# Early pages, a new order of the projection jobs, and the rotary half as a permutation on TensorE, in an eight-core decoder trunk

## The chip, the cores and the metric

The kernel runs on 8 cores of one Trainium2 chip, as one program with each core's own data. Time is device microseconds of the slowest core. Three runs of the kernel before took 375.91, 343.02 and 341.83 us, median 343.02. Nothing is exchanged between cores: each recomputes the keys and values of the whole 512-token prompt and keeps 64 prompt rows and one sample sequence of 4 tokens for itself, so it works on 68 rows of its own.

## The reference

One layer of a hybrid decoder, one step, with `SEQ` 512, `D_MODEL` 1024, 8 heads of 64 in each of two attention branches, 1024 past tokens, and a SwiGLU of 2816:

```
h  = RMSNorm(x);  z = h @ w_in      # q,k,v of FoX | forget logits | q,k,v of DSW | two gates
A  = forgetting attention (FoX): logit q.k/8 + sum of log sigmoid(f), causal;
     sample rows read 8 pages of 128 past tokens through page_table
B  = dilated window attention (DSW) with rotary on q and k; sample rows read a window state
m  = sigmoid(g_fox) * (A @ w_o_fox) + sigmoid(g_dsw) * (B @ w_o_dsw)
x  = x + m @ w_out;   x = x + SwiGLU(RMSNorm(x))
rope: x1, x2 = halves of a head; [x1*cos - x2*sin, x2*cos + x1*sin]
```

Outputs are y, the new keys, values and forget logs, and the two window buffers moved on by 4 tokens (1020 old rows copied to the new buffer).

## The kernel before

Everything is fp32. A product of the prompt's keys and values is made in three passes of rounded parts (weight rounded x input rounded, weight rest x input rounded, weight rounded x input rest). ScalarE rounds a weight unit (`round_w`, L476) and VectorE makes its rest in the unit's own place (`rest_w`, L657).

Weights come in units of 1 MB (`unit_place0` to `15`). Units 0 to 19 are eight blocks of `w_in`: keys (KF), queries (QF), values (VF) of FoX, first gate (GA), keys (KDW), queries (QDW), values (VDW) of DSW and second gate (GB). Then come WO (4 units), WX = `w_out` (4), FF (24) and DN = `w_down` (11). The first 28 go through a ring of eight places in turn (L176). SyncE (SP) issues all of them in one written order, and before each it waits until the unit that had the place is used (L318). The two copies of the window buffers, `win_k` (L390) and `win_v` (L393), stand between weight units on the same queue.

TensorE (PE) works through a list of `JOBS` (L281): `k` is one 128-feature block of keys for all tokens (L936, 48 products), with its head mean of squares after it (`mean`, L906), `q` the own queries (`narrow`, L861), `v` a tile of 128 tokens of values (L992), `vg` and `vt` the sample's own values, `f`, `ft`, `c` the forget logits and their cumulative sum (L1035, L1037), `g` the first gate (`rows_p` L913 for prompt rows, `rows_s` L919 for sample rows). A job takes one of two pairs of banks and so waits for the copy out of the job two before it (`main_used`). ScalarE copies jobs out in the same order, and makes the head rstd with two table functions, Ln and Exp (L499, L501).

For the DSW keys and query VectorE applies rotary (`norm`, L685): four multiplies of 32 partitions each (L702) bring the other half of each head to its place and multiply it with sin, then come times cos, the sum, and times rstd.

After the jobs come the eight head-pair steps of prompt attention (scores L880, L882; probabilities turned L1069; output L1088), between whose steps the second gate's products are spread as filler (`gate_b`, L1054). Then come the sample's FoX scores over the pages (L1099, L1101), its DSW scores (L1109), their transposes and outputs, the output projections of the branches, and the merge (L811). GpSimd (POOL) gathers the eight FoX pages by indirect DMA (L453) once the last value job has freed the room of x, in which they lie. Transfers of `w_out` and SwiGLU weights follow as places come free; the rest of the program is the merge, `w_out`, and SwiGLU in three steps and eleven down units.

## Time and profile before

| | before |
|---|---|
| median of 3 runs | 343.02 us |
| the profiled execution, its own time | 340.78 us |
| its span, slowest core (3) | 338.9 us |
| spans of the cores | 335.3 to 338.9 us |
| mean granted clock of the cores | 0.970 to 0.980 |
| PE busy | 301.7 us (89%) |
| VectorE, ScalarE, POOL busy | 99.1, 114.0, 24.8 us |
| moved by DMA | 80.81 MB, mean 238 GB/s |

The stages of core 3, from the chain of waits: first keys from 28 us, values from 66, first gate from 91, second keys from 103, second values from 141, attention from 166, merge from 231, SwiGLU from 244, down products from 310, end at 338.9. A slice of the page is 8.47 us long. Busy shares are means over stages; which wait ends last is read in the chain. A granted clock of 1.00 means TensorE at the higher of its two levels, 2.4 GHz, and 0.50 would be 1.2 GHz throughout.

### The profile page before, as it was taken

What the parts mean: (1) busy time and instruction counts of PE and PEld (TensorE: products, weight loads), DVE (VectorE), ACT (ScalarE), POOL (GpSimd) and SP (SyncE); (2) the same over time, 40 slices, a digit from 0 to 9 for tenths busy, and PEclk for the clock granted to TensorE, in tenths of its full rate; (3) what the DMA queues carried; (4) which work ended last, traced back from release to release, by engine and by line L of the source; (5) the groups of instructions that cost most, each with busy time, mean ns of one, the idle gap of its engine ahead of it and who ended that gap; (6) DMA issues with size and microseconds to landing.
All of it is one profiled execution on the core that took longest, in us unless ns stands there. A gap on an engine that the chain in (4) does not pass through costs nothing.

```text
span 338.9 us, 6749 instructions; the slowest of 8 cores (335.3 to 338.9 us)
## 1 busy us (share of the span) xinstructions
PE 301.7 (89%) x3033; PEld 195.8 (58%) x3033; DVE 99.1 (29%) x171; ACT 114.0 (34%) x178; POOL 24.8 (7%) x47
## 2 busy tenths in 40 slices
PE   0498997499999999599969999999999999999686
PEld 0298977278649996378623653533433343447686
DVE  0796116510041487850110632112300200202000
ACT  2756778431412377842102641330220200101000
POOL 3134100010000000001271000000000000000000
PEclk9999999989999999899987999999999999999999
DMA  6999947930057706790299999999999999999911
GB/s 146 318 334 328 324 139 231 268 123 2 19 228 229 271 0 223 183 332 8 27 173 294 320 339 345 335 341 336 329 345 317 314 319 288 318 348 314 343 47 37
DMA packets 14240, 80.81 MB, mean 238 GB/s; under 512 B 2774, under 2 KB 3222, under 8 KB 6978
## 3 DMA queue, kind: packets, MB, share of 16 engines
q1 hardware_dynamic: 11314, 75.19, 68.8%
q0 software_dynamic: 1184, 4.23, 4.6%
q10 hardware_dynamic: 1712, 0.94, 1.8%
q8 instruction: 24, 0.39, 0.5%
q14 instruction: 6, 0.05, 0.1%
HBM read 79.52 MB, written 5.02 MB: 249 GB/s over the span
## 4 chain that ended last, share of the span: by engine, by line
PE 81%; DVE 7%; ACT 4%; issue 4%; DMA 4%; SPq 0%; ACTq 0%; DVEq 0%
PE psum L913 20%; PE psum L992 14%; PE psum L919 12%; PE psum L936 12%; PE psum L861 9%; DMA unit_place<-win 4%; PE psum L880 2%; DVE w_rest L657 2%; PE psum L906 2%; ACT w_rounded L476 2%; PE psum L1088 1%; PE psum L1069 1%; PE psum L1153 1%; PE psum L1004 1%; PE psum L1131 1%
## 5 line engine op out<-in xcount | busy, mean ns | idle before, releaser
L913 PE MATMUL psum<-unit_place,normed 128*64 128x512 f32 (+1 forms) x192 | 40.4, 563 | 0.0
L657 DVE TENSOR_TENSOR w_rest<-unit_place,w_rounded 128x2048 fp32r<-128x2048 f32 x8 | 18.3, 2290 | 28.0 <-ACT w_rounded L476 28.0
L861 PE MATMUL psum<-hidden,unit_place 128*64 128x68 f32 x704 | 21.8, 223 | 4.2 <-issue 4.2
L913 PEld LDWEIGHTS psum<-unit_place,normed 128*64 128x64 f32 x192 | 12.9, 136 | 21.7 <-issue 21.7
L992 PE MATMUL psum<-w_rounded,x_rounded 128*128 128x512 f32 x64 | 18.6, 438 | 6.5 <-ACT logf_abs L528 3.6
L861 PEld LDWEIGHTS psum<-hidden,unit_place 128*64 128x64 f32 x704 | 21.2, 137 | 4.9 <-issue 4.9
L919 PE MATMUL psum<-unit_place,normed 128*32 128x256 f32 x352 | 23.2, 382 | 0.0
L936 PE MATMUL psum<-x_rounded,w_rounded 128*128 128x258 f32 x128 | 19.3, 307 | 1.9 <-ACT w_rounded L476 1.9
L919 PEld LDWEIGHTS psum<-unit_place,normed 128*32 128x32 f32 x352 | 11.1, 109 | 15.2 <-issue 8.9
L936 PEld LDWEIGHTS psum<-x_rounded,w_rounded 128*128 128x128 f32 x128 | 17.7, 206 | 3.6 <-ACT w_rounded L476 3.1
L992 PEld LDWEIGHTS psum<-w_rounded,x_rounded 128*128 128x128 f32 x64 | 13.0, 206 | 11.4 <-ACT logf_abs L528 4.5
L848 DVE SCALAR_TENSOR_TENSOR ffn_rows<-psum,rstd,ffn_rows 128x512 f32<-128x512 f32 (+1 forms) x3 | 2.1, 706 | 58.9 <-ACT ffn_rows L632 58.9
L936 PE MATMUL psum<-x_rounded,w_rest 128*128 128x258 f32 x128 | 17.1, 284 | 0.9 <-DVE w_rest L657 0.9
L992 PE MATMUL psum<-w_rest,x_rounded 128*128 128x512 f32 x64 | 17.3, 415 | 0.0
L520 ACT ACTIVATE values<-psum,x_rstd_by_token 128x512 f32<-128x512 f32 x8 | 5.5, 688 | 34.7 <-PE psum L992 34.7
L936 PE MATMUL psum<-x_rest,w_rounded 128*128 128x258 f32 x128 | 17.1, 283 | 0.0
L936 PEld LDWEIGHTS psum<-x_rounded,w_rest 128*128 128x128 f32 x128 | 16.1, 189 | 1.1 <-DVE w_rest L657 1.1
L913 PE MATMUL psum<-unit_place,x_own_normed 128*64 128x512 f32 x64 | 16.2, 635 | 0.4 <-ACT values L520 0.4
L992 PE MATMUL psum<-w_rounded,x_rest 128*128 128x512 f32 x64 | 16.2, 395 | 0.0
L936 PEld LDWEIGHTS psum<-x_rest,w_rounded 128*128 128x128 f32 x128 | 16.1, 189 | 0.0
L476 ACT CAST w_rounded<-unit_place 128x2048 fp32r<-128x2048 f32 x8 | 15.1, 1898 | 2.7 <-DMA unit_place<-win 2.7
L992 PEld LDWEIGHTS psum<-w_rest,x_rounded 128*128 128x128 f32 x64 | 13.2, 206 | 3.3
(257 smaller groups left out, 401.7 us busy)
## 6 DMA issues: line engine op xcount, KB each, us to landing
unit_place<-win SPq DMA_DIRECT2D x20, 1024.0 KB, 12.2
unit_place<-ff SPq DMA_DIRECT2D x16, 1024.0 KB, 21.2
unit_place<-dn SPq DMA_DIRECT2D x11, 1024.0 KB, 26.4
unit_place<-ff SPq DMA_DIRECT2D x8, 768.0 KB, 23.6
unit_place<-wo SPq DMA_DIRECT2D x4, 1024.0 KB, 12.8
unit_place<-wx SPq DMA_DIRECT2D x4, 1024.0 KB, 16.7
x_whole<-x SPq DMA_DIRECT2D x4, 516.0 KB, 11.4
win_k<-sk SPq DMA_DIRECT2D x1, 2040.0 KB, 18.8
```

What stands on the lines that cost most here:

```text
L476: nc.scalar.copy(wh[:, q % 2], ring_raw[place_of(n)]).then_inc(wh_ok, 1)
L520: nc.scalar.activation(vr[:, br, t], bank[b], ACT.Copy, scale=rxT[:, t:t + 1]).then_inc(main_used, 1)
L657: V.tensor_tensor(ring_rest[s], ring_raw[s], wh[:, q % 2].bitcast(f32), ALU.subtract).then_inc(wl_ok, 1)
L861: i = mm(out[g:g + 64], w_[:, g:g + 64], x_, start=start, stop=stop, **kw)
L880: i = mm(score_bank(n), QB[:, n], kT[:, n, 0:TP], start=True, stop=(n >= NP))
L906: i = mm(bank[4 + hf][:, 0:n], headw, sq[r % 2][:, hf * HN:hf * HN + n], start=True, stop=True)
L913: i = mm(out[64 * h:64 * h + 64, 0:n], x_[:, 0:OWN], w_[:, n * h:n * h + n], start=first, stop=last)
L919: i = mm(out[32 * j:32 * j + 32, 0:256], x_[:, S0:OW], w_[:, 256 * j:256 * j + 256], start=first, stop=last, skip_group_check=True)
L936: i = mm(bank[bank_of(j) + hf][:, 0:HN], w_part((KF, KDW)[br], k)[a][:, m * 128:m * 128 + 128], xpart[e][:, k, hf * HN:hf * HN + HN], star ...
L992: i = mm(bank[b], xpart[e][:, k, t * 128:t * 128 + 128], w_part(blk[br], k)[a], start=(n == 0 and k == 0), stop=(n == 2 and k == KT - 1))
L1004: i = mm(bank[b][g:g + 32], xo[:, k, S0:OW], w_whole(n0 + k // 4, k % 4), start=(k < 4), stop=(k >= 4), skip_group_check=True)
L1069: i = nc.tensor.transpose(bank[3 + m % 2][:, c * 128:c * 128 + 128], P[m % 3][:, c * 128:c * 128 + 128], ident)
```

## The change

The blocks of `w_in` are reordered so that the second gate (GB) comes fifth, and a table gives the places of the ring. The gate becomes the job `("g", 1)` right after `c`, followed by DSW's q; then the DSW keys and values. The page gather starts as soon as the second gate's products are done, into ring places 2 to 5 that GB held, with the last page in a room shared with two tiles of DSW values. The sample's FoX cumulative sum, scores, transposes and output stand between and right behind the second value tiles. Both gates' sigmoids are taken straight from PSUM. The first two tiles of each value block are computed half by half of the weights. The branch products of FoX stand between the DSW sample steps. `win_v` is issued after unit 13, and the second half of WO, the late constants and WX wait for the FoX sample product (`so_ps`). In `mean`, each DSW key and query also gets a product of a 128x128 permutation with the raw keys, into banks 6 and 7, and one VectorE multiply with sin reads it from PSUM.

```diff
-KF, QF, VF, GA, KDW, QDW, VDW, GB = range(8)
+KF, QF, VF, GA, GB, QDW, KDW, VDW = range(8)
...
+PLACES = list(range(8)) + [0, 1, 2, 3, 4, 5, 6, 7, 0, 1, 6, 7] + [0, 1, 6, 7, 2, 3, 4, 5]
+FF_PLACES = [14, 15, 8, 9, 10, 11, 12, 13, 0, 1, 6, 7, 2, 3, 4, 5]
...
-                [("k", i) for i in range(4, 8)] + [("vg", 1), ("q", 1), ("vt", 1)] + V_TILES[1])
+        JOBS = ([("k", i) for i in range(4)] + [("vg", 0), ("q", 0), ("r",), ("f",), ("vt", 0)] + V_TILES[0] + [("ft",), ("g", 0), ("c",), ("g", 1), ("q", 1)] +
+                [("k", i) for i in range(4, 8)] + [("vg", 1)] + V_TILES[1][0:2] + [("vt", 1)] + V_TILES[1][2:])
...
-            for n in range(RING + 4, U_WO + 2):
+            unit(12)
+            unit(13)
+            sp.dma_start(win_v, sv[DS:PAST]).then_inc(win_stored, 16)
+            for n in range(14, U_WO + 2):
                 unit(n)
-            sp.dma_start(win_v, sv[DS:PAST]).then_inc(win_stored, 16)
             wait_block_used(sp, VDW)
-            sp.wait_ge(cache_in[NPG // 2 - 1], 16)
             sp.dma_start(dkT, dk).then_inc(dsw_in, 16)
-            for c in range(NDW):
+            for c in range(3):
+                sp.dma_start(dvr[c], dv[c]).then_inc(dsw_in, 16)
+            sp.wait_ge(so_ps, 1)
+            for c in range(3, NDW):
                 sp.dma_start(dvr[c], dv[c]).then_inc(dsw_in, 16)
             sp.wait_ge(qk_ok, NNORM)
+            for n in range(U_WO + 2, U_WX):
+                unit(n)
             sp.dma_start(lt, late).then_inc(late_in, 16)
...
-            wait_block_used(pool, VDW)
+            wait_block_used(pool, GB)
             for n in range(NPG):
-                pool.indirect_dma_start(out=cache[:, n, :], out_offset=None, in_=table,
+                pool.indirect_dma_start(out=page[n], out_offset=None, in_=table,
...
-                    nc.scalar.copy(zp[:, 0], bank[b])
-                    nc.scalar.copy(zs[:, 0], bank[b + 1][:, 0:256]).then_inc(main_used, 1)
-                if job[0] == "q":
-                    round_w(4 * job[1] + 3)
...
+                    nc.scalar.activation(zp[:, job[1]], bank[b], ACT.Sigmoid)
+                    nc.scalar.activation(zs[:, job[1]], bank[b + 1][:, 0:256], ACT.Sigmoid).then_inc(main_used, 1)
+                if job == ("k", 7):
+                    round_w(6)
+                    round_w(7)
+                elif job == ("g", 1):
                     round_w(4)
                     round_w(5)
...
-                for g in range(0, 128, 32):
-                    step.done(V.tensor_tensor(half[g:g + 32], src[g ^ 32:(g ^ 32) + 32], sin[g:g + 32], ALU.mult))
-                step.wait()
+                dve.wait_ge(ms_ps, r + 1)
+                if kind == "k":
+                    V.tensor_tensor(halves(half), pair(6), halves(sin), ALU.mult).then_inc(rot_ok, 1)
...
+                if dsw(r) and r > 5:
+                    pe.wait_ge(rot_ok, r - 5)
                 key = NORMS[r][0] == "k"
-                for hf in range(2 if key else 1):
-                    n = HN if key else NP * OW
-                    i = mm(bank[4 + hf][:, 0:n], headw, sq[r % 2][:, hf * HN:hf * HN + n], start=True, stop=True)
+                for w_, src, b in ((headw, sq[r % 2], 4),) + (((perm, u[r % 2], 6),) if dsw(r) else ()):
+                    for hf in range(2 if key else 1):
+                        n = HN if key else NP * OW
+                        i = mm(bank[b + hf][:, 0:n], w_, src[:, hf * HN:hf * HN + n], start=True, stop=True)
...
+                if job == ("v", 1, 2):
+                    sample_scores_fox()
+                elif job == ("v", 1, 3):
+                    sample_turned(0)
...
-            for k in range(KT):
-                i = gate_product(rows_s, bank[6], GB, k)
-            i.then_inc(gbs_ps, 1)
...
+            sample_out(0)
             for n in range(2 * NP + 3):
+                if n == 2:
+                    sample_out_turned(0)
...
-                if n < 2:
-                    gate_b(((0, 1), (2,))[n])
...
+            branch_product(0, rows_p, bank[7])
+            sample_turned(1)
+            branch_product(0, rows_s, bank[4])
+            sample_out(1)
             pe.wait_ge(a_ok, 2 * NP)
...
+            branch_product(1, rows_p, bank[1])
+            sample_out_turned(1)
             pe.wait_ge(sa_ok, 4)
...
+            branch_product(1, rows_s, bank[3])
```

On SP's queue, before, from unit 14 of `w_in` to the DSW sample keys (`win` rows are weight units, `wo` the output projections; the second keys' units are the first two `win` rows of places 2 and 3 ahead of these):

```order
L374 DMA unit_place6_108<-win 128x2048
L374 DMA unit_place7_109<-win 128x2048
L374 DMA unit_place0_102<-win 128x2048
L374 DMA unit_place1_103<-win 128x2048
L374 DMA unit_place2_104<-win 128x2048
L374 DMA unit_place3_105<-win 128x2048
L374 DMA unit_place4_106<-wo 128x2048
L374 DMA unit_place5_107<-wo 128x2048
L393 DMA win_v<-sv 32x16320
L396 DMA dsw_sample_keys_88<-dk 128x2560
```

and in the change, from unit 12 on (the second keys' units are places 0 and 1 of `win`):

```order
L380 DMA unit_place4_107<-win 128x2048
L380 DMA unit_place5_108<-win 128x2048
L399 DMA win_v<-sv 32x16320
L380 DMA unit_place6_109<-win 128x2048
L380 DMA unit_place7_110<-win 128x2048
L380 DMA unit_place0_103<-win 128x2048
L380 DMA unit_place1_104<-win 128x2048
L380 DMA unit_place6_109<-win 128x2048
L380 DMA unit_place7_110<-win 128x2048
L380 DMA unit_place0_103<-wo 128x2048
L380 DMA unit_place1_104<-wo 128x2048
L403 DMA dsw_sample_keys_87<-dk 128x2560
```

`win_v` has moved from behind the units to ahead of the last six of them, the second keys' among them.

On PE, before, from the end of the cumulative sum (`logf`) into the second keys (`w_rest2` and `w_rest3` hold their weight rests):

```order
L1035 MATMUL psum<-consts_masks_50,logf_145 8x128
L1037 MATMUL psum<-consts_masks_50,logf_tile_sums_146 8x128
L936 MATMUL psum<-x_rounded_64,w_rounded_87 128x258 x16
L936 MATMUL psum<-x_rounded_64,w_rest2_96 128x258 x8
L936 MATMUL psum<-x_rounded_64,w_rest3_97 128x258 x8
L936 MATMUL psum<-x_rest_63,w_rounded_87 128x258 x16
```

and in the change, from the same place over the second gate and q to the first of the keys with its mean and its permutation (`qk_raw`):

```order
L1148 MATMUL psum<-consts_masks_50,logf_tile_sums_147 8x128
L943 MATMUL psum<-unit_place2_105,x_own_normed_77 64x512 x4
L943 MATMUL psum<-unit_place3_106,x_own_normed_77 64x512 x4
L943 MATMUL psum<-unit_place4_107,x_own_normed_77 64x512 x4
L943 MATMUL psum<-unit_place5_108,x_own_normed_77 64x512 x4
L949 MATMUL psum<-unit_place2_105,x_own_normed_77 32x256 x8
...
L888 MATMUL psum<-x_own_normed_77,unit_place7_110 64x68 x8
L966 MATMUL psum<-x_rounded_64,w_rounded_86 128x258 x16
L966 MATMUL psum<-x_rounded_64,w_rest0_95 128x258 x8
L966 MATMUL psum<-x_rounded_64,w_rest1_96 128x258 x8
L966 MATMUL psum<-x_rest_63,w_rounded_86 128x258 x16
L936 MATMUL psum<-qk_squared0_121,consts_first_49 128x258 x2
```

Between `c` and the keys now stand the second gate (L943, L949) and q (L888); after a key's products come two groups of 258 columns, one on the squares and one on the raw keys.

On VectorE, before, one key's steps:

```order
L683 TENSOR_TENSOR qk_raw0_118<-psum,x_rstd_65 128x516
L702 TENSOR_TENSOR rope_part_124<-qk_raw1_119,consts_first_49 32x516 x4
L704 TENSOR_TENSOR qk_raw1_119<-qk_raw1_119,consts_first_49 128x516
L706 TENSOR_TENSOR qk_raw1_119<-qk_raw1_119,rope_part_124 128x516
L709 TENSOR_TENSOR keys_80<-qk_raw1_119,qk_rstd1_123 128x516
```

and in the change:

```order
L711 TENSOR_TENSOR qk_raw1_120<-psum,x_rstd_65 128x516
L730 TENSOR_TENSOR rope_part_125<-psum,consts_first_49 128x516
L733 TENSOR_TENSOR qk_raw0_119<-qk_raw0_119,consts_first_49 128x516
L736 TENSOR_TENSOR qk_raw0_119<-qk_raw0_119,rope_part_125 128x516
L739 TENSOR_TENSOR keys_79<-qk_raw0_119,qk_rstd0_123 128x516
```

Four multiplies of 32 partitions have become one of 128 that reads PSUM.

## Rows read from the trace of the kernel before

**Rows 1.** The page's 40 slices: PE and DVE busy (tenths), DMA's GB/s.
```profile
PE   0498997499999999599969999999999999999686
...
DVE  0796116510041487850110632112300200202000
...
GB/s 146 318 334 328 324 139 231 268 123 2 19 228 229 271 0 223 183 332 8 27 173 294 320 339 345 335 341 336 329 345 317 314 319 288 318 348 314 343 47 37
```

**Rows 2.** Chain of waits, core 5: start us, us, what.
```profile
176.00 18.87 DMA fox_pages<-table,page_rows
...
195.49 0.69 PE psum L1074 x2
```

**Rows 3.** Windows, core 3: A:B, length, busy per engine, PEclk, DMA share, GB/s.
```profile
142.00:148.00 6.00, 6.00 (x21) 4.74 (x20) 5.61 (x11) 1.40 (x3) 0.00 (x0) 0.72 1.12 261
173.00:180.00 7.00, 4.06 (x18) 1.22 (x19) 0.00 (x0) 0.00 (x0) 3.34 (x6) 0.72 0.93 242
```

**Rows 4.** Groups by line, core 3: xcount, busy us, mean ns, idle before.
```profile
L476 ACT CAST w_rounded<-unit_place 128x2048 fp32r<-128x2048 f32 x8 | 15.1, 1898 | 2.7 <-DMA unit_place<-win 2.7
L501 ACT ACT_TABLE_LOAD x10 | 12.8, 1283 | 0.2
...
L657 DVE TENSOR_TENSOR w_rest<-unit_place,w_rounded 128x2048 fp32r<-128x2048 f32 x8 | 18.3, 2290 | 28.0 <-ACT w_rounded L476 28.0
L702 DVE TENSOR_TENSOR rope_part<-qk_raw,consts_first 32x516 f32<-32x516 f32 x16 | 11.0, 687 | 0.5
```

**Rows 5.** Chain of waits, core 3: start us, us, what.
```profile
90.84 7.09 PE psum L913 x32
97.93 3.59 PE psum L919 x64
...
103.04 11.76 PE psum L936 x96
114.81 0.87 PE psum L906 x4
115.68 5.78 PE psum L936 x48
...
128.99 1.85 PE psum L1004 x16
130.84 3.93 PE psum L861 x126
134.78 1.43 issue
...
141.47 7.37 PE psum L992 x24
...
149.29 16.71 PE psum L992 x72
```

**Rows 6.** DMA issues at 105, 137 and 164 to 200 us: KB, us to landing.
```profile
unit_place<-win SPq DMA_DIRECT2D x2, 1024.0 KB, 12.8
...
win_v<-sv SPq DMA_DIRECT2D x1, 2040.0 KB, 18.5
...
q0 software_dynamic: 1152, 4.23, 42.9%
```

**Rows 7.** Windows of the stretch behind the values (whole, L919, L913, scores), core 3.
```profile
166.00:231.40 65.40, 60.99 (x573) 27.84 (x572) 18.72 (x62) 20.12 (x54) 9.70 (x18) 0.95 0.96 295
...
166.00:219.60 53.60, 7.71 (x64) 2.70 (x64) 0.94 0.96 286
...
166.00:219.60 53.60, 9.10 (x32) 2.06 (x32) 0.94 0.96 286
...
202.90:207.50 4.60, 4.60 (x33) 1.39 (x32) 0.00 (x0) 0.00 (x0) 0.00 (x0) 1.00 0.98 324
```

**Rows 8.** Chain of waits, core 3, pauses in the down products.
```profile
314.58 2.13 issue
...
321.44 2.02 issue
```

More of the change, by code:

```diff
@@ L566, in _ @@
                 if n == 0:
-                    act.wait_ge(gbs_ps, 1)
-                    nc.scalar.copy(zs[:, 1], bank[6][:, 0:256]).then_inc(gbs_ok, 1)
+                    sample_out_rows(0)
+                elif n == 2:
+                    sample_attended(0)
                 if 2 <= n < 2 * NP + 2:
@@ L798, in _ @@
             V.tensor_scalar(snm[:, 1:2], smd[:, 2:3], -1.0, None, ALU.mult).then_inc(sm_ok, 1)
[L800 to L815 removed]
+            merge(0, m_p[:, 0], bank[7], zp[:, 0], 1)
+            dve.wait_ge(se_ok, 3)
+            V.reciprocal(sri[:, 1:2], ssm[:, 2:3]).then_inc(sr_ok, 1)
+            merge(0, m_s[:, 0], bank[4][:, 0:256], zs[:, 0], 2)
             for i in range(2):
@@ L867, in keep_clock @@
                 for _ in range(n):
[L868 removed]
+                    mm(bank[b], ident, c1[:, 0:512], start=True, stop=True)
             def x_mean():
@@ L956, in _, with value_pair @@
             mean(0)
+            def value_pair(br, h):
+                j = job_no[("v", br, 0)]
+                for a in range(2):
+                    pe.wait_ge((wh_ok, wl_ok)[a], 4 * br + 3 + h)
+                    for t in range(2):
+                        if h + a == 0:
+                            pe.wait_ge(main_used, j - 1 + t)
+                        for e in range(2 - a):
+                            for k in range(4 * h, 4 * h + 4):
+                                i = mm(bank[bank_of(j + t)], xpart[e][:, k, t * 128:t * 128 + 128], w_part((VF, VDW)[br], k)[a],
+                                       start=(h + a + e == 0 and k == 0), stop=(h + a == 2 and k == KT - 1))
+                        if h + a == 2:
+                            i.then_inc(main_ps, 1)
@@ new lines, in sample_turned @@
+            def sample_turned(br):
+                n, S = (NPG, NDW)[br], (SF, SD)[br]
+                at, new = ((2048, bank[3][0:DS, 128:256]), (0, bank[1][0:DS, 128:256]))[br]
+                pe.wait_ge(se_ok, br + 2)
+                if br == 0:
+                    pe.wait_ge(rs_ok, NNORM)
+                for ch in range(n):
+                    nc.tensor.transpose(psum[:, at + 128 * ch:at + 128 * ch + 128], S[:, 128 * ch:128 * ch + 128], ident)
+                nc.tensor.transpose(new, S[:, 128 * n:128 * n + DS], ident).then_inc(spT_ps, 1)
@@ new lines, in sample_out @@
+            def sample_out(br):
+                n = (NPG, NDW)[br]
+                pe.wait_ge(spT_ok, 2 * br + 2)
+                out = bank[(7, 2)[br]]
+                for ch in range(n):
+                    for c in range(NP):
+                        v = page[ch][:, W + 128 * c:W + 128 * c + 128] if br == 0 else dvr[ch][:, 128 * c:128 * c + 128]
+                        mm(out[32 * c:32 * c + 2 * DS, 0:128], PS[br][:, ch, 8 * c:8 * c + 8], v, start=(ch == 0), stop=False)
+                for c in range(NP):
+                    i = mm(out[32 * c:32 * c + 2 * DS, 0:128], PS[br][0:DS, n, 8 * c:8 * c + 8], vs[:, br, 128 * c:128 * c + 128], start=False, stop=True)
+                i.then_inc(so_ps, 1)
@@ new lines, in sample_out_turned, with branch_product @@
+            def sample_out_turned(br):
+                pe.wait_ge(os_ok, br + 1)
+                nc.tensor.transpose(bank[(7, 5)[br]][:, 128 - 128 * br:256 - 128 * br], OS[br], ident).then_inc(sot_ps, 1)
+            def branch_product(br, rows, out):
+                for k in range(NP):
+                    n = U_WO + 2 * br + k // 2
+                    wait_unit(pe, n)
+                    i = rows(out, A[:, NP * br + k], wide(n, k % 2), k == 0, k == NP - 1)
+                i.then_inc(mo_ps, 1)
```

318 lines of the change are left out of this document (154 added, 164 removed).

## The prediction

> **What bounds the kernel now.** I read the page first: TensorE (PE) is busy 9 tenths or more in most of the 40 slices [rows 1], so an edit on another engine is worth only what it makes PE wait. The reader sees in the slices where PE falls under 9 tenths (around 55 to 65, 138 and 175 us) and that the DMA engines move some 0.33 MB a microsecond without a pause from about 185 us to 325 us [rows 1]. Then the chains of waits of two cores. On core 5 it runs through the page gather: the last page takes 18.87 us and PE's sample cumulative sum starts only after it [rows 2]. On core 3, the slowest, the same stretch goes through PE itself: the row half of the second gate trickles. The windows show it: from 173 to 180 us PE is busy 4.06 of 7 us, while the core's first stores and the pages are under way [rows 3]. So the early pages remove a wait that PE had largely covered with other work, and I priced the change on PE, stage by stage, on core 3.
>
> **The price of the rotary half.** The four multiplies leave VectorE: 16 of 687 ns for the keys [rows 4], and q1's. A key's four become one over the same columns, so of about 0.7 us by the same row, so VectorE has 2 us less to do per key. Around the second keys it is busy up to 8 tenths [rows 1], yet PE sets the pace: the chain from 103 to 131 us is made of PE rows without a gap between them, 5.78 us of products and 0.87 of mean per key [rows 5]. I take nothing for the relief. Its bounds are 0 and, if VectorE did pace the three later keys, -6. What is added lies on PE in full: per key the same two products as the mean, 0.87 us [rows 5], for q1 about half. 4 x 0.87 + 0.46 = 3.94 us.
>
> **The new order, up to the second keys.** The first gate's logf products still end at about 103 us: the rounding of units 2 and 3, 1.90 us [rows 4], no longer stands before the first value tiles, but the second tile now waits for a copy; I take 0 and keep -1 to +1.5. The second gate then needs the bank that ScalarE reads with a sigmoid, whose table load is 1.28 us [rows 4] plus the two reads (about 1 us together): it starts near 103.9 and takes 7.09 + 3.59 = 10.68 us [rows 5], to 114.6. q1 takes 3.93 + 1.43 + 0.29 = 5.65 us [rows 5], to 120.2.
>
> What is late next is the weights of the second keys, units 16 and 17. Before, four units were issued from 101.6 us and the last two landed 12.8 us after issue, at 117.7 [rows 6]. Now the window copy win_v, 18.5 us to landing in the trace before [rows 6], is issued ahead of them at about 92 instead of at 137. Its data held the engines for about 14.6 us there (137.4 to 152), so here to 106.6; the four units end some 1.5 us later than before, near 119.1. And the pages start at about 116, right behind the second gate. They took 4.23 MB and 42.9% of the engines over 36 us, 15.4 us of all sixteen [rows 6], so the last 3 us of unit 17 are shared and it lands near 122.3. The Trainium skill's page "DMA: Bandwidth & Descriptors", section "Issuing engines are not separate DMA queues", says that transfers run on the same 16 engines whoever starts them. By it the pages do delay unit 17, as I take it; if they ran beside it for nothing, the sum below would be 3.2 us smaller. Rounding takes 1.90 and the rest 2.29 us [rows 4], with 0.5 us of hand-over: the keys start at **S = 127**. PE stands idle 6.8 us there. Bounds: 122.2 (units as in the trace before, 117.7 + 4.5) and 135 (every byte from 102 us on at half rate, unit 17 near 130.5).
>
> After such a pause the records show the lower clock: the first value tiles after the pause of 136.5 to 141.5 us ran at a granted clock of 0.72 in the mean over 142 to 148 [rows 3], that is half the time at 1.2 and not at 2.4 GHz, and their first 24 products took 7.37 us where the later ones need 72 in 16.71, or 5.57 for 24 [rows 5]: 1.8 us. I take 1.7 again.
>
> **From S to the merge.** Keys: 4 x 5.78 + 0.92 + 3 x 1.74 + 1.7 = 30.9; value products for own rows 1.85; values 96 x 0.232 = 22.3; last mean 1.74; cumulative sum 0.9; waiting for a copy and a norm inside the values about 1.2; the scores over pages 4.60 [rows 7]. That is S + 63.5 = 190.5 at the end of the values, where before it was 166.0. From there before needed 65.40 us to the merge's first VectorE step, PE busy 60.99 of it [rows 7]. Gone are the gate's products, 7.71 and 9.10 us [rows 7], the scores 4.60 and the cumulative sum 0.9: 38.7 remains. The gate was also filler; without it the end of the attention pipeline shows its own latencies. PE idled 4.41 us there before, 2.94 of it in the trickle [rows 3, 7]; for the uncovered ends I estimate the remaining 1.5 and as much again, 3.0. 38.7 + 3.0 = 41.7, so the merge starts at 232.2 against 231.4: **+0.8 us**. The 107.5 us behind it (merge, output, SwiGLU) have the same products in the same order.
>
> The same as a balance of what goes and comes: the trickle with its stretched products -7.0, the gate's first half at the lower clock -2.0 (9.10 against 7.09), the pause before the values -5.0 and its clock -1.8, the other pauses of the sample stage -1.5; against them the permutation 3.9, the pause before the keys 6.8 and its clock 1.7, the sigmoid 0.9, the uncovered ends 3.0, the waits inside the values 1.2. That is +0.2; the 0.6 that is left comes from rounding S and the sums.
>
> **Cover that gets thinner.** WO's second half, the late constants and WX now wait for the first sample product, about S + 71.5 = 198.5. From there 42 MB are left; at 0.329 MB a microsecond, the mean of the slices from 195 to 320 us [rows 1], plus 4.5 us for stores in small packets, they end at 331. PE starts on the last down unit at about 334 before, 335 now. I cost this at nothing; the cover is 4 us. At 0.30 it would be gone and 8 us missing.
>
> **Rivals.**
> 1. *Weights in time* (faster, 0.20). The window copy does not delay the units: S = 122.2, a pause of 2 us and no slow clock, -4.8 - 1.7. And PE's pauses of 2.13 and 2.02 us with nothing to wait for [rows 8], go with the denser order: -4.2. Sum 0.8 - 10.7 = -9.9, 330.9 on this execution, about 332 timed. For it: units landed 12.8 us after issue even when four came together. Against: nothing in the change touches the down products.
> 2. *Second keys starved* (slower, 0.17). Window copy, units and pages share the engines by halves: S = 135, +8 more, 349.6 here and 350.6 timed. It decides from a landing of unit 17 after 128. For it: the last page needed 18.87 us on core 5 [rows 2] while sharing. Against: in most of 102 to 115 us only the window copy's rest competes.
> 3. *The trickle comes back* (slower, 0.10). What PE lost from 173 to 180 us, 2.94 idle [rows 3] and 4.1 in stretched products (7.71 against 3.59), recurs when the stores meet the now denser sample scores: +7.0, 348.6 here, 349.6 timed. For it: it happened only while stores and pages ran. Against: pages will be done by then.
> 4. *The transfers of the tail become the bound* (0.08): between 0.30 and 0.329 MB a microsecond, +0 to +8.
>
> **How the numbers follow.** The profiled execution took 340.78 us (span 338.9), 2.2 under the median of the runs shown, 343.02; the nearest other run, 341.83, is 1.05 above it. 340.78 + 0.8 = 341.6, and with these 1.05, **343** as a timed run. Two per cent, about what a measurement here can tell from no change, is 6.9 us: faster is under 336.2, slower over 349.9. My case has 0.45, with the bounds of S and the first values (-6 to +4) all inside. Rival 1 gives 0.17 to faster and 0.03 to the middle; rival 2 0.14 to slower and 0.03 to the middle, rival 3 0.06 and 0.04, rival 4 0.03 and 0.05. So faster 0.17, same 0.60, slower 0.23. The range leaves out the lower half of rival 1 and the ends of rivals 2 to 4: 335 to 352; my case alone has 337 to 347.
>
> **What will show it.** The chain should no longer hold a page transfer on any core, nor 173 to 180 us as a trickle. The second gate should end near 115, q1 near 120; between q1 and the first of the second keys PE should be idle 5 to 8 us, ended by VectorE's weight rest after a transfer of unit 17 near 122, with a granted clock under 0.8 right after. Key jobs should be 7.5 us apart with 1.74 us of means and permutations. Rotary steps should fall on VectorE to one of about 0.7 us without a wait on PE. Merge near 232. I am wrong if the first key job starts before 123 or after 131, if VectorE turns up in the chain between keys, or if the down products wait on DMA.

## The result

The changed kernel took 358.65 us in the median of 4 runs (356.30 to 369.16), against 343.69 for the kernel before: 4.3% slower, ratio 1.0431 with a 95% interval of 1.0336 to 1.0526. The forecast was 343, and 335 to 352. Ratios leave out runs with cores held at a lower clock; on the chip of the first four experiments nearly every run had some, so that there only cores at a mean clock of 0.95 or more are read.

The page of the changed kernel, from its slowest core (2): the span, the busy times, the slices of PE, the granted clock, DMA's share and GB/s (8.94 us each), the chain by engine, and the median landing times.

```profile
span 357.6 us, 6800 instructions; the slowest of 8 cores (343.2 to 357.6 us)
PE 310.9 (87%) x3059; PEld 207.0 (58%) x3059; DVE 88.8 (25%) x156; ACT 113.1 (32%) x176; POOL 24.7 (7%) x49
...
PE   0599988499999163999999989999999999999776
PEclk9999998879999676999999999999999999999968
DMA  7999756900296999500600199999999999999951
GB/s 160 318 324 339 255 198 180 330 0 2 76 275 147 301 297 331 225 3 0 236 0 0 20 216 269 332 317 324 345 342 346 327 318 330 269 342 350 332 238 35
...
PE 74%; DMA 11%; DVE 7%; issue 3%; ACT 3%; ACTq 2%; SPq 0%
...
unit_place<-win SPq DMA_DIRECT2D x20, 1024.0 KB, 17.7
...
unit_place<-dn SPq DMA_DIRECT2D x11, 1024.0 KB, 32.9
```

PE is busy 9 us longer in a span 19 us longer. There is now a deep hole in the slices from 116 to 143 us, with a granted clock down to 0.6, and the chain holds 11% of DMA where it held 4%. The median landing of a `w_in` unit rose from 12.2 to 17.7 us and that of a down unit from 26.4 to 32.9.

The chain of waits of core 2, from the first values to the second keys, and the end (start us, us, what):

```profile
71.33 11.30 PE psum L998 x40
82.63 11.29 PE psum L1103 x48
...
94.68 7.09 PE psum L943 x32
...
107.05 28.25 DMA unit_place<-win
135.32 1.91 ACT w_rounded L493
137.25 2.30 DVE w_rest L685
...
139.69 7.70 PE psum L966 x48
147.39 0.92 PE psum L936 x4
148.31 5.78 PE psum L966 x48
154.08 1.74 PE psum L936 x8
...
339.25 2.55 issue
```

The row at 107.05 is the miss: 28 us of the chain are one weight unit (unit 17) on its way. It answers no row of before, where the keys followed `c` at once [rows 5]. After it come the rounding and the rest, then the keys at 139.7. The first of them took 7.70 us where the next takes 5.78, with a granted clock of 0.50 until 143.3; a slow first key was forecast, and so were the 1.74 us of means and permutations per key.

The pause is not in one piece, as the sum had it (6.8 us between q1 and the keys). q1 itself, which was to end at 120, had to wait for its own units 14 and 15: on core 2 PE stood idle 7.16 us ahead of q1, which ran from 124.6 to 131.3, and 8.37 us ahead of the first key. The page has the wait in q1's row (busy us, mean ns, idle us before and what ended it; both q jobs together):

```profile
L888 PE MATMUL psum<-x_own_normed,unit_place 128*64 128x68 f32 x256 | 11.3, 261 | 9.9 <-DMA unit_place<-win 7.2
```

The same stages on all eight cores, worked out from the timelines of PE, in us, median and range over the cores of one profiled execution each:

| stage | before | changed | forecast |
|---|---|---|---|
| start of the first gate | 89.0 (88.1 to 92.0) | 92.0 (89.0 to 94.7) | no change |
| first gate to second keys | 12.1 (12.1 to 12.2) | 41.8 (37.9 to 45.0) | 36.2 |
| second keys to second values | 37.7 (37.6 to 39.5) | 33.3 (31.3 to 33.9) | |
| second values to branch products | 78.8 (78.3 to 79.2) | 58.8 (58.8 to 59.4) | |
| branch products to products of the merge | 12.3 (12.3 to 12.4) | 15.3 (15.3 to 15.4) | |
| these three together | 128.8 | 107.4 | 106.6 |
| products of the merge to down products | 76.9 (76.8 to 76.9) | 76.9 (76.8 to 76.9) | no change |
| down products to their end | 26.9 (24.9 to 28.5) | 29.8 (27.2 to 33.0) | no change |

(The forecast's 105.2 us ran to the merge's first VectorE step, 1.4 before its first product.) Three rows carry the loss: the wait for the second keys' weights, the start, and the tail. As cores differ by up to 7 us in the wait alone and the slowest sets the time, the time grew by more than the medians say.

### The profile page after: what moved, and what is told of

The parts are those of the page before. It is cut to its first block, busy times and chain, and to the rows that moved or that the text cites. A ratio compares the mean times of both kernels' runs of the same rounds, so it can differ in the third digit from the quotient of the medians.

```text
span 357.6 us, 6800 instructions; the slowest of 8 cores (343.2 to 357.6 us)
## 1 busy us (share of the span) xinstructions
PE 310.9 (87%) x3059; PEld 207.0 (58%) x3059; DVE 88.8 (25%) x156; ACT 113.1 (32%) x176; POOL 24.7 (7%) x49
## 4 chain that ended last, share of the span: by engine, by line
PE 74%; DMA 11%; DVE 7%; issue 3%; ACT 3%; ACTq 2%; SPq 0%
PE psum L943 17%; PE psum L966 11%; PE psum L949 9%; PE psum L888 8%; DMA unit_place<-win 8%; PE psum L998 6%; PE psum L1103 6%; PE psum L936 4%; DMA x_whole<-x 3%; DVE x_rest L695 2%; DVE w_rest L685 2%; PE psum L907 1%; PE psum L1189 1%; PE psum L1216 1%; PE psum L1131 1%
## 5 line engine op out<-in xcount | busy, mean ns | idle before, releaser
L943 PE MATMUL psum<-unit_place,normed 128*64 128x512 f32 (+1 forms) x192 | 40.4, 563 | 0.0
L966 PE MATMUL psum<-x_rounded,w_rounded 128*128 128x258 f32 x128 | 21.3, 328 | 9.2 <-DVE w_rest L685 8.4
L888 PEld LDWEIGHTS psum<-hidden,unit_place 128*64 128x64 f32 x704 | 24.4, 151 | 5.7 <-issue 5.7
L888 PE MATMUL psum<-hidden,unit_place 128*64 128x68 f32 x704 | 25.0, 238 | 2.9 <-issue 2.9
L966 PEld LDWEIGHTS psum<-x_rounded,w_rounded 128*128 128x128 f32 x128 | 19.4, 224 | 11.3 <-issue 8.5
L943 PEld LDWEIGHTS psum<-unit_place,normed 128*64 128x64 f32 x192 | 12.9, 136 | 21.7 <-issue 21.7
L949 PE MATMUL psum<-unit_place,normed 128*32 128x256 f32 x352 | 23.2, 382 | 0.0
L493 ACT CAST w_rounded<-unit_place 128x2048 fp32r<-128x2048 f32 x8 | 15.0, 1898 | 16.2 <-DMA unit_place<-win 16.2
L888 PE MATMUL psum<-x_own_normed,unit_place 128*64 128x68 f32 x256 | 11.3, 261 | 9.9 <-DMA unit_place<-win 7.2
L949 PEld LDWEIGHTS psum<-unit_place,normed 128*32 128x32 f32 x352 | 11.1, 109 | 15.2 <-issue 8.9
L966 PE MATMUL psum<-x_rounded,w_rest 128*128 128x258 f32 x128 | 17.5, 287 | 0.3 <-DVE w_rest L685 0.3
L888 PEld LDWEIGHTS psum<-x_own_normed,unit_place 128*64 128x64 f32 x256 | 10.7, 171 | 11.5 <-issue 11.5
L966 PEld LDWEIGHTS psum<-x_rest,w_rounded 128*128 128x128 f32 x128 | 16.1, 189 | 0.0
L998 PE MATMUL psum<-w_rounded,x_rounded 128*128 128x512 f32 x32 | 10.2, 444 | 5.1 <-ACT logf_abs L571 3.2
L943 PE MATMUL psum<-unit_place,x_own_normed 128*64 128x512 f32 x64 | 14.2, 595 | 0.4 <-ACT values L563 0.4
L895 PE MATMUL psum<-consts_first 128*128 128x512 f32 x4 | 3.8, 1101 | 11.8 <-DMA consts_first<-cst 11.8
L552 ACT ACTIVATE qk_squared<-qk_raw 128x516 f32<-128x516 f32 x8 | 5.1, 635 | 25.5 <-DVE qk_raw L711 25.5
## 6 DMA issues: line engine op xcount, KB each, us to landing
unit_place<-win SPq DMA_DIRECT2D x20, 1024.0 KB, 17.7
unit_place<-dn SPq DMA_DIRECT2D x11, 1024.0 KB, 32.9
x_whole<-x SPq DMA_DIRECT2D x4, 516.0 KB, 12.2
```

Of the source, the lines that this page charges most:

```text
L493: nc.scalar.copy(wh[:, q % 2], ring_raw[place_of(n)]).then_inc(wh_ok, 1)
L552: nc.scalar.activation(sq[r % 2], u[r % 2], ACT.Square).then_inc(main_used, 1)
L888: i = mm(out[g:g + 64], w_[:, g:g + 64], x_, start=start, stop=stop, **kw)
L943: i = mm(out[64 * h:64 * h + 64, 0:n], x_[:, 0:OWN], w_[:, n * h:n * h + n], start=first, stop=last)
L949: i = mm(out[32 * j:32 * j + 32, 0:256], x_[:, S0:OW], w_[:, 256 * j:256 * j + 256], start=first, stop=last, skip_group_check=True)
L966: i = mm(bank[bank_of(j) + hf][:, 0:HN], w_part((KF, KDW)[br], k)[a][:, m * 128:m * 128 + 128], xpart[e][:, k, hf * HN:hf * HN + HN], star ...
```

## The experiments

The question was which of four things made the wait and the rest: the window copy issued ahead of the second keys' weights, the pages beside them, the permutation, or something in the start and the tail.

**1. The window copy back behind the weight units.** The edit, on SP's list:

```diff
             unit(12)
             unit(13)
-            sp.dma_start(win_v, sv[DS:PAST]).then_inc(win_stored, 16)
             for n in range(14, U_WO + 2):
                 unit(n)
+            sp.dma_start(win_v, sv[DS:PAST]).then_inc(win_stored, 16)
```

> The changed kernel with the window copy win_v issued again behind the weight units, after the second output-projection unit, as in the kernel before; the early pages stay. Theory A (the second keys' weights are squeezed by the window copy ahead of them and by the pages beside them): unit 17 lands near 122 us instead of 124 to 135, the second keys start near 126 on the slow cores, and the time falls by 6 to 8 us from 358.7, to about 351. Rival B (the pages alone squeeze them): a fall of 0 to 2 us. Rival C (the delay lies elsewhere, in the start before 95 us or in the tail behind 240 us): no change.

Cores at full clock: 334.7 to 344.9 us, median 338.8, over 16 of them, against a median of 335.6 for the kernel before on that chip. The changed kernel's spans had been 343.2 to 357.6. The slowest of these cores fell by some 13 us, so the copy was a large cause, and a fall of 6 to 8 us was too little to expect. It was timed again on another chip:

> The changed kernel with nothing but the window copy back behind the weight units, timed again where its fast runs can be compared. Theory A: with half the copy early the kernel was 2.0% slower than before, with the whole 4.3%, so with none of it early 0 to 1%: ratio 1.00 to 1.012, the second keys 31 us after the first gate's start. Rival G (the pages and the order cost as much): ratio 1.02 or more.

345.5 us in the median of 8 runs, ratio 1.0099 (1.0058 to 1.0139). First gate to second keys took 31.7 us in the median (30.2 to 32.7). Moving this one DMA took back 3.3 of the 4.3%.

**2. The pages later.** On POOL, ahead of the gather:

```diff
             wait_block_used(pool, GB)
+            pool.wait_ge(wl_ok, 6)
             for n in range(NPG):
```

> The changed kernel with the page gather started only when both weight rests of the second keys are ready, so behind the landing of unit 17; the window copy stays early. Theory A: the copy and the units alone are done near 122, the keys start near 127, a fall of about 5 us, to about 353. Rival B (the pages alone): the keys start near 123, a fall of 9 to 11 us. Rival C: no change; if the pages now land too late for the sample scores a rise by what PE then waits behind the second values' cumulative sum.

Cores at full clock: 343.2 to 351.4 us, median 347.3. Timed again:

> The changed kernel with nothing but the pages moved behind the weight rests, the window copy still early, timed again where its fast runs can be compared. Cores at the full clock spanned 343 to 351 us on the other chip against 335 to 345 with the copy back. Theory A (the copy's bytes ahead of the weights are the larger share, the pages the smaller): ratio 1.025 to 1.033. Rival B (the pages are the larger share): 1.015 or less.

Two runs give 353.2 and 353.5 us, too few for an interval: 5 us under the changed kernel's median, and 3.3% over the kernel before on that chip, at the upper end of theory A's 2.5 to 3.3. The stage was 38.4 us (36.6 to 40.0). So with the copy early the pages take 3.4 us, and the copy without them the 6.7 that are left against 31.7. The two are not independent: with the copy back, all 10.1 us go though the pages stay early. Theory A's 5 us fits; the pages alone are not the cause.

**3. Both out of the way.** Edits 1 and 2 together.

> Both edits together: window copy behind the weight units and pages behind the weight rests. Theory A: the units land as in the kernel before, 16 us after issue, the keys start near 123, a fall of 9 to 12 us, to 347 to 350, with the start before 95 us and the tail left as they are. Rival B: no more than with the pages alone. Rival C: no change.

Cores at full clock: 333.9 to 343.9, median 339.3, the same as with the copy back alone. Once the copy is gone, the pages cost nothing that shows here: on core 5 of the run with the copy back, unit 17 landed at 120.3, 4.5 us after the first page was issued, so only the end of its way was shared.

**4. Half of the copy early.** 512 rows where the change has them, 508 where the kernel before has them:

```diff
-            sp.dma_start(win_v, sv[DS:PAST]).then_inc(win_stored, 16)
+            sp.dma_start(win_v[0:512], sv[DS:DS + 512]).then_inc(win_stored, 16)
             for n in range(14, U_WO + 2):
                 unit(n)
+            sp.dma_start(win_v[512:], sv[DS + 512:PAST]).then_inc(win_stored, 16)
```

> The changed kernel with 512 of the 1020 rows of the window copy issued where the change has them and the rest where the kernel before has them. Theory A (the copy's bytes hold the DMA engines ahead of the weights): half of the delay goes; from the first gate's start to the second keys 36 us, between 42 with the whole copy early and 31 without, and 5 to 6 us off the time. Rival G (not the bytes but the place of any copy in the queue, or only the pages): no more than 2 us off.

Ratio 1.0203 (1.0147 to 1.0260), from 3 runs. The stage was 33.0 us (31.8 to 34.1): not half of the delay was left, but 1.3 of 10.1 us. So the time fell more than rival G allowed (8 to 10 us, by ratio or by median), and time and stage both fell more than A allowed. What counts is how much of the copy is left when the units are issued: half of it landed 0 to 4.4 us after the first unit was issued, over the eight cores, the whole of it 4.6 to 11.9 us after. That the pages' 3.4 us went with it, as in experiment 3, is likely but was not tested. The 1% in time against the copy wholly back is not explained by this stage, and the two were timed on different chips.

How it runs shows in the transfers of core 2 of the changed kernel, of DMAs issued from 88 to 97 and from 97 to 112 us (KB each, median us to landing); then those of core 5 with the copy back, issued from 97 to 112:

```profile
win_v<-sv SPq DMA_DIRECT2D x1, 2040.0 KB, 22.4
unit_place<-win SPq DMA_DIRECT2D x4, 1024.0 KB, 18.7
```

```profile
unit_place<-win SPq DMA_DIRECT2D x4, 1024.0 KB, 10.7
```

and in windows of core 2 of the changed kernel (length, busy of PE, PEld, DVE, ACT, POOL, granted clock, DMA share, GB/s):

```profile
104.00:108.00 4.00, 4.00 (x62) 2.37 (x54) 0.00 (x0) 1.92 (x4) 0.00 (x0) 1.00 1.50 308
113.00:114.00 1.00, 1.00 (x10) 0.17 (x10) 0.00 (x0) 0.00 (x0) 0.00 (x0) 1.00 0.00 0
116.00:120.00 4.00, 1.48 (x28) 0.65 (x20) 0.00 (x0) 0.87 (x2) 1.31 (x2) 0.95 0.96 285
120.00:124.00 4.00, 0.00 (x0) 0.00 (x0) 0.00 (x0) 0.00 (x0) 3.09 (x4) 0.50 0.97 321
```

These windows count a packet, with all its time and bytes, where it starts; so a share can exceed 1, as from 104 to 108, and 0.00 from 113 to 114 means only that no packet starts there. What fills that time is seen in the queue's line for 110 to 111 us (packets, MB, share of 16 engines):

```profile
q1 hardware_dynamic: 11, 0.72, 345.0%
```

Eleven packets of 65 KB start in this microsecond, and 345% of 16 engines is 55 us of packet time, some 5.0 us each: pieces of the copy, which hold their engines until about 116.

The copy is issued at 94.8, behind units 12 and 13, which land at 101.1 and 106.1, and lands 22.4 us after its issue, at 117.2. The four units are issued from 105.4 to 107.1, run at full rate only from 116 on, and land from 121.4 to 135.3; the pages, issued from 118.4, run with them. So the units did not share the engines with the copy: they stood behind it until it was all but done. The Trainium skill's page "DMA: Bandwidth & Descriptors", section "Queues, rings and completion order", says that SP has one ring on each DMA engine and that an engine takes the descriptors of a ring in their order. The trace agrees: units on the same queue as the copy waited for it, while pages from another queue went on beside the units. The row of 120 to 124 also shows the granted clock at 0.50 (1.2 GHz) while PE stands idle.

The chain of waits holds the same transfer with the pages later (core 2), with half the copy early (core 2) and with the copy back (core 5):

```profile
106.33 22.66 DMA unit_place<-win
```

```profile
103.42 16.05 DMA unit_place<-win
```

```profile
104.14 16.19 DMA unit_place<-win
...
124.78 8.75 PE psum L966 x48
```

With the row at 107.05 that is 28.3, 22.7, 16.1 and 16.2 us: first the pages go, then what was left of the copy. The last row shows that the first key is slow there too (8.75 us).

**5. The rotary half.** In the changed kernel, the four multiplies again (and no permutation in `mean`):

```diff
-                dve.wait_ge(ms_ps, r + 1)
-                if kind == "k":
-                    V.tensor_tensor(halves(half), pair(6), halves(sin), ALU.mult).then_inc(rot_ok, 1)
...
+                dve.wait_ge(main_used, job_no[NORMS[r]] + 1)
+                for g in range(0, 128, 32):
+                    step.done(V.tensor_tensor(half[g:g + 32], src[g ^ 32:(g ^ 32) + 32], sin[g:g + 32], ALU.mult))
+                step.wait()
...
-                for w_, src, b in ((headw, sq[r % 2], 4),) + (((perm, u[r % 2], 6),) if dsw(r) else ()):
+                for w_, src, b in ((headw, sq[r % 2], 4),):
```

> The changed kernel with the rotary half by VectorE's four multiplies again, no permutation products on TensorE; the order and the transfers stay. If PE sets the pace of the second keys: 3.9 us less on PE, so 3.5 to 4 us faster than the changed kernel, about 355. If the four multiplies on VectorE would set the pace in this order (it also makes two weight rests there): no gain, or up to 4 us slower. If the squeeze hides it: no change.

Cores at full clock: 337.8 to 353.3, median 347.5, like that of the pages later. Too scattered for 4 us; it was measured with the copy out of the way:

> The changed kernel with the window copy back behind the weight units and with the four multiplies on VectorE in place of the permutation. With the copy back, cores at the full clock spanned 335 to 345 us (median 339), against 343 to 358 in the changed kernel; with the four multiplies alone 338 to 353. Theory A (both costs are separate and on PE): 335 to 336 in the median of such cores, the second keys' stage 3 us shorter. Rival D (with the weights in time VectorE's multiplies set the pace of the keys): 339, no gain over the copy alone.

342.2 us in the median, ratio 1.0032 (1.0003 to 1.0060), against 1.0099 with the copy back and the permutation. The stage from second keys to second values shrank from 32.7 to 30.3 us, and the next from 58.8 to 58.2: 3.0 of the 3.94 us of products. VectorE does not set the pace with four multiplies.

And the permutation alone in the kernel before, with the edits of `mean`, of `norm` and of the constants only:

> The kernel before with nothing changed but the rotary half: permutation on PE, one multiply on VectorE. Theory A: 3.9 us of products on PE's path, nothing back from VectorE: 3 to 4 us slower, about 1%. Rival F (VectorE paced the pause before the second values, which a shorter norm ends sooner): 0 to 2 us slower, or up to 2 us faster.

Ratio 0.9997 (0.9943 to 1.0051): nothing that can be measured, rival F. The timeline of PE on core 6 shows where the products went: the first value products behind the pause, in the kernel before and then with the permutation (start us, us, what; in brackets PE's idle time ahead of them and what ended it):

```profile
138.39 3.42 PE L992 MATMUL psum<-w_rounded,x_rounded 128*128 128x512 f32 x8 [3.68 <-DVE w_rest L657]
```

```profile
142.63 2.11 PE L997 MATMUL psum<-w_rounded,x_rounded 128*128 128x512 f32 x8 [2.10 <-DVE w_rest L657]
```

Second keys to second values took 39.4 us against 37.7: 1.7 us more for 3.5 us more of products. The pause before the values, which ScalarE's rounding and VectorE's rest end, shrank from 3.68 to 2.10 us. Behind the shorter pause the clock stayed up on core 6 (granted 1.00 from 142.6 to 148.4, where it had been 0.77 from 138.4 to 145.7): the eight products took 2.11 us where they had taken 3.42, and the whole first tile 5.83 where it had been 7.37 on core 3 [rows 5]. It did so on six of the eight cores; on cores 0 and 3 the eight products took 3.61 and 3.65 us behind the same pause. So the permutation filled time that PE lost anyway. The next stage, from the second values to the branch products, took back another 1.0 us.

**6. The start and the tail.** Added to experiment 5's second run: the first block's values tile by tile, and two SwiGLU units issued ahead of SP's wait for the first sample product.

```diff
-                if kind != "v" or job[2] > 1:
+                if kind != "v" or job[2] > 1 or job[1] == 0:
...
-                    if t == 0:
+                    if t == 0 and br:
                         value_pair(br, 0)
...
-                    elif t > 1:
+                    elif t > 1 or br == 0:
+                        if t == 0:
+                            pe.wait_ge(wl_ok, 4)
...
+            unit(U_FF)
+            unit(U_FF + 1)
             sp.wait_ge(so_ps, 1)
```

> As the run before it, and the first two SwiGLU units issued ahead of the wait for the first sample product, and the first block's values again tile by tile, not half by half of the weights. Theory A with the start and the tail as two more costs: the first gate starts 2 us earlier, down products end 28 us after their start and not 30, so 331 to 332 on cores at the full clock, some 1% faster than the kernel before (334 to 335 on this measure). Rival E (start and tail are scatter and not costs of the order): 335, as the run before it.

340.55 us, ratio 0.9965 (0.9933 to 0.9998): a third of a per cent faster than the kernel before, and the fastest of the versions that do all the work. The first gate started at 89.3 us in the median against 90.6. The chain of its core 2 and of the changed kernel's core 2 (above) show why:

```profile
62.95 0.64 ACT logf_abs L573
63.63 24.09 PE psum L1103 x96
...
88.48 7.09 PE psum L941 x32
```

The 96 value products run without a stop once ScalarE's step on the forget logits is over, 24.9 us from its end to the gate. In the changed kernel the second tile waits for a copy that stands behind two table functions, and it is 27.9 us (66.75 to 94.68). The tail hardly moved, 29.9 us against 30.2. The permutation with the same repairs:

> As the run with all four repairs, but the permutation on PE kept. That run had a ratio of 0.9965 to the kernel before. Theory A (PE sets the pace of the second keys, the permutation's 3.9 us lie on its path): ratio 1.005 to 1.009. Rival F (as in the kernel before, where the permutation cost nothing that could be measured): 0.995 to 1.000.

342.7 us, ratio 1.0010 (0.9976 to 1.0044): the permutation costs 1.5 us here by the two ratios, whose intervals overlap. That is under A's range and over F's. The tail was 28.9 us, where it had been 32.3 with the copy back alone, so whether the two early units help is not settled.

> As the run with all four repairs, and the page gather started only when both weight rests of the second keys are ready. Theory A (what delay is left on some cores, 38.5 us from first gate to second keys on one against 30.2 on others, is the pages beside the weights): every core near 30 to 31 us, ratio 0.985 to 0.993. Rival H (that scatter is of the weights among the cores, not of the pages): scatter stays, ratio 0.995 to 1.000.

343.6 us, ratio 1.0043 (1.0006 to 1.0080): later pages do not help once the copy is gone, they cost 0.8%. The stage from first gate to second keys stayed at 31.1 us (30.2 to 32.9), with much the scatter of the run with early pages and the permutation (30.2 to 33.0), as rival H had it; the 38.5 us of one core in the run without the permutation came again in neither. The second keys to second values took up to 36.1 us where it had been 31.5 at most.

**7. Does the tail wait for transfers?** The last eight down units' transfers were cut to 128 of 2048 columns, so that the products there use old numbers:

```diff
+                elif n >= U_DN + 3:
+                    sp.dma_start(unit_2d[s][:, 0:128], src[:, 0:128]).then_inc(w_in[s], 16)
```

> The changed kernel with only the first 128 of 2048 columns transferred of each of the last eight down units: 7.9 of 8.4 MB of the last transfers are left out, so the down products there use old numbers. Theory T (the transfers bound the tail of the changed kernel): the transfers end 20 us or more sooner, the pauses between down products go, and from their start to their end it takes 22 to 25 us instead of 27 to 33 (median 29.8). Rival U (the pauses are PE's own, with its code or its order): 28 us or more, the pauses stay.

> The kernel before with the same eight transfers cut to 128 columns. Theory T (there the transfers end at 324 us, 12 us before PE, and its two pauses of 2.0 to 2.1 us stand while they still run): if the running transfers make the pauses too, 22 to 25 us instead of 24.9 to 28.5 from the start of the down products to their end; if transfers matter only where PE waits for a unit, no change before and a gain in the changed kernel alone.

From the start of the down products to their end it took 21.9 us on every core of both kernels (the extremes were 21.8 and 21.9), where it had been 24.9 to 28.5 before and 27.2 to 33.0 in the change. One run each: 350.50 and 338.42 us. The chain of core 4 of the changed kernel so cut, and of core 3 of the kernel before so cut:

```profile
324.03 7.72 PE psum L890 x256
331.75 0.70 PE psum L1218 x5
332.45 13.43 PE psum L890 x448
```

```profile
307.87 7.72 PE psum L863 x256
...
316.28 13.43 PE psum L863 x448
```

No pause is left in either. So the rows that the trace calls "issue" [rows 8] go away with the transfers. They cost 5.0 us in the kernel before and 7.9 in the changed one. Where the pauses stand says more. PE's timeline of the kernel before, core 3:

```profile
309.57 5.01 PE L861 MATMUL psum<-hidden,unit_place 128*64 128x68 f32 x161
316.71 3.06 PE L861 MATMUL psum<-hidden,unit_place 128*64 128x68 f32 x95 [2.13 <-issue]
```

On all eight cores of the kernel before, the two pauses stand behind the 161st and the 283rd down product; in the changed kernel, the large ones behind the 256th, 383rd and 510th. They are 127 or 128 of PE's products apart. A down unit has 64 products, so 161 and 283 lie in the middle of a unit, where no wait for a unit ends. A regular step in PE's own program fits a wait for its instructions, which come by DMA too (queue q8, "instruction", on the page: 24 packets in each kernel). That reading is argued and not shown: no run here moved the instructions. In the windows of core 3 of the changed kernel, DMA runs at full share to 338 us, where on core 3 of the kernel before the transfers were all but done by 324:

```profile
322.00:338.00 16.00, 12.59 (x336) 12.05 (x334) 0.00 (x0) 0.66 (x2) 0.00 (x0) 0.89 1.00 338
338.00:342.00 4.00, 1.27 (x39) 1.13 (x36) 0.00 (x0) 0.00 (x0) 0.00 (x0) 0.88 0.37 141
```

## Why the prediction was wrong

The sign was missed: forecast was no change, measured was 4.3% slower, and the time is outside the range.

**The step that failed is the landing of unit 17.** The sum had the copy's data hold the engines to 106.6, and the four units, issued from 101.6, end "some 1.5 us later" for it, near 119.1. Of the 5 us by which the copy reaches past the units' issue it charged 1.5, and gave no reason for so little. In the runs the units, on the copy's own queue, waited until it was all but done. The run with the pages later has the copy without the pages: there the copy landed at 105.1 to 109.3 us on the odd cores, near the forecast, and unit 17 still only at 122.3 to 123.9; on the even cores they landed at 115.0 to 116.6 and 127.2 to 129.0. The term was 1.5 and measured 6.7 us (38.4 against 31.7). The 14.6 us itself was read too simply: from 137.4 to 152 the trace before also has two units ahead of the copy in the queue, landing at 143.9 and 148.6.

The next term, 3.2 us for the pages, was right in size (3.4), but by luck: the sum had only the last 3 us of unit 17 shared, and on core 2 the pages ran beside the units for some 17 us (118.4 to 135.3). With the copy back, where only about 4 us were shared, later pages took nothing off. The sum without either holds: 122.2 against a first gate at 90.8 makes 31.4, measured 31.1 with both out of the way. With both in the way unit 17 landed at 123.7 to 135.3 us over the eight cores, not 122.3. The rule that the prediction cites from the Trainium skill's page "DMA: Bandwidth & Descriptors", section "Issuing engines are not separate DMA queues", that transfers share the engines whoever starts them, held for the pages beside the units; for the copy ahead of them on one queue the order in the queue decided.

**Rival 2 had the number, not the mechanism, and rival 4 came with it.** Rival 2 put S at 135 and the time at 350.6, and was to be told by a landing of unit 17 after 128. It came after 128 on five of the eight cores, and S was 128.1 to 139.7, 134.2 in the median. But rival 2 had copy, units and pages share the engines by halves, and the trace shows the units behind the copy, so that it met the number is in part luck. It had only 0.17, against "only the window copy's rest competes", which is what did it. Its time was still 8 us under the measured one: the rivals were taken one at a time, while a late S and a tail slowed by transfers add.

**The tail was costed at nothing.** "The cover is 4 us" compared the end of the transfers with PE's last down unit. It left out that transfers which are still running make PE pause inside a unit too: these pauses, which rival 1 counted as PE's own, "with nothing to wait for", already cost 5.0 us in the kernel before, and 7.9 in the change. The 2.9 us more is the term that was put at nothing, and rival 1's 4.2 us of gain could not be had by a denser order.

**The start was taken at 0, with -1 to +1.5.** It was +3.0 in the median and +3.8 on the slowest core against the slowest before. Of this 1.3 to 1.7 us went with the order by halves (90.6 to 89.3 and 91.9 to 90.2, in runs on other chips); the rest was not traced to an edit.

**The permutation** was sized right as work (0.87 us more per key) and nearly right as cost in the new order (3.0 us of stages, 1.5 to 2.3 by the ratios of the timed runs). From VectorE's relief no gain showed, as forecast. That the same products were free in the old order was not foreseen: there the pause before the values had room for them, and on six of eight cores the clock stayed up behind the shorter pause.

**As forecast came** the end of the page wait (no transfer of pages in the chain of any core), the length of the second gate, key jobs 7.5 us apart, the slow first key, and VectorE staying out of the chain between keys. From the second keys to the merge's first step, 105.2 us were forecast; core 3 took 106.3. The end of q1 near 120 and the single pause behind it did not come: q1 waited for its own units, from about 119 on core 3 and to 124.6 on core 2.

By ratios, then: 1.0431 as changed; 1.0099 with the copy back; 1.0010 with start and transfer order repaired as well; 0.9965 without the permutation. The early pages and the new order by themselves are worth a third of a per cent, with an interval that ends just short of nothing (0.9933 to 0.9998).

## What to carry to other kernels

A bulk copy whose end nobody waits for is not free: put on a queue ahead of weights, it can delay them by most of what is left of it when they are issued (here 6.7 us in the median, where 4.6 to 11.9 us were left), so issue it where the queue's next transfer has slack. Price a transfer by what stands ahead of it on its own queue first and by what runs beside it second. Look also for a weight that was loaded early before and is loaded just in time now: in the kernel before, the second keys' units had been issued some 49 us before their use, and here they are issued only behind the first gate. A pause that the trace gives to nothing can be tested by cutting the bytes of the transfers that run then.

## What the runs showed that was not expected

A copy of 2.04 MB from memory to memory took 15.2 to 22.5 us to land over the eight cores of the changed kernel, while the two weight units of 1 MB just ahead of it took 6.0 to 9.4 in the median of the two on cores 1 to 3. The copies of the even cores took 21.9 to 22.5 us and those of the odd ones 15.2 to 17.5, and with the pages later the split was the same (21.8 to 23.4 and 15.4 to 19.0); in the kernel before (16.5 to 21.0) there is none. In each pair of cores, 0 and 1, 2 and 3 and so on, the one that issued its copy later was the slower. While core 3 ran its copy, the transfers of core 2 fell from 352 GB/s (96.8 to 98.8 us) to 202 (98.8 to 104.6). A contest between the two is one reading; no run tested it. The cores of one execution differ more when a transfer sets the pace: 7 us in the stage from the first gate to the second keys in the changed kernel, 0.1 us before.
